# Loading x first and bringing the first modulation blocks in two batches, with GpSimd making the first weights' low parts

## The edit

Six things change, all before the fifth output group of the first projection.

1. x is loaded by SP behind `params` and ahead of the weights, and no longer by ACT.
2. The four first modulation blocks become two batches: blocks 0 and 2 (shift and scale of chunks 0 to 3), then 1 and 3. There are six batches in all in place of five, so one fold, one copy and some bias instructions more.
3. TensorE runs block 0, the norm's two matmuls, block 2, the fold, seven `keep_busy` matmuls, and then the lead groups. Block 1 stands ahead of chunk 2; block 3 and the second fold stand ahead of chunk 4. Six `keep_busy` matmuls of the norm are gone.
4. `split_norm` pauses after chunk 3 for the second copy, bias and gains.
5. GpSimd makes the low parts of the first three weight parts; DVE sums the squares in its place.
6. The first projection block is third in the stream and not fifth. Its first three parts are loaded behind the first two modulation blocks, the fourth behind all four.

```diff
-        ADA_BATCHES = [[(0, 0, 4)], [(0, 4, 12)], [(1, 0, 10)], [(1, 10, 12), (2, 0, 6)], [(2, 6, 12)]]
+        ADA_BATCHES = [[(0, 0, 1), (0, 2, 3)], [(0, 1, 2), (0, 3, 4)], [(0, 4, 12)], [(1, 0, 10)], [(1, 10, 12), (2, 0, 6)],
+                       [(2, 6, 12)]]
...
                         for k in range(kc - 2):
+                            if between:
+                                between(k)
...
-                    stream[-1][2] = len(parts)
+                    entry[2] = len(parts)
...
-            for _ in range(2):
-                ada_block()
-            norm("mix0", TOK, False, 6)
-            for _ in range(ADA_START - 2):
-                ada_block()
+            ada_block()
+            norm("mix0", TOK, False)
+            ada_block()
             ada_fold(0)
+
+            def second_half(k):
+                if k in (2, 4):
+                    ada_block()
+                if k == 4:
+                    ada_fold(1)
...
             load(params[:, :], dram["params"], "consts_in")
+            load(x[:, :, :], dram["x"], "x_in")
+            late = []
...
+                    late.append((n, at, size))
+                    continue
                 load(ring[n % RING][:, at:size], dram[name][blk][:, at:size], f"weights_in{n % RING}")
+                if n == ADA_START and late:
+                    m, at, size = late.pop()
+                    load(ring[m % RING][:, at:size], dram[stream[m][0]][stream[m][1]][:, at:size], f"weights_in{m % RING}")
...
-            load(consts[:, 0:N_C0], dram["c0"], "c0_in")
             split_until(PARTS)
-            split_norm("mix0", TOK, 0, 0)
+
+            def second_half():
+                ada_copy(1)
+                load(consts[:, 0:N_C0], dram["c0"], "c0_in")
+
+            split_norm("mix0", TOK, 0, 0, pause=second_half)
...
                 for c in range(DC + 1):
-                    if name == "mix0" and c == 1:
-                        split_until(PARTS)
...
+                    halted = pause and c == DC // 2
+                    if c < DC and not halted:
+                        scaled_chunk(c)
                     if c:
+                        low_chunk(c - 1)
+                    if halted:
+                        pause()
+                        scaled_chunk(c)
...
+            for c in range(1, DC - 1):
+                dve.wait_ge(*squared("mix0", c + 1))
+                if c > 1:
+                    dve.wait_ge(*summed("mix0", c - 1))
+                V.tensor_tensor(sq_sum, sq_sum, sq[:, c % 2, :], ALU.add).then_inc(sem("norm_added"), 1)
             norm_root("mix0", TOK)
             ada_bias(0)
-            ada_gains(0, 0)
-            split_norm("mix0", TOK, 0, 0)
+            ada_gains(0, 0, 0, 4)
+
+            def second_half():
+                ada_bias(1)
+                ada_gains(0, 0, 4, 8)
+
+            split_norm("mix0", TOK, 0, 0, pause=second_half)
...
-            add_squares("mix0", slice(0, TOK))
+            for q in range(PARTS):
+                pool.wait_ge(sem("w_hi_ready"), q + 1)
+                nc.gpsimd.tensor_tensor(split_part(w_lo, q), raw_part(q), split_part(w_hi, q).bitcast(F32), ALU.subtract)\
+                    .then_inc(sem("w_lo_ready"), 1)
```

More of the change, by code:

```diff
@@ L564, in part_used, with split_linear @@
                 parts[-1][3] = used[0]
-            def split_linear(name, blocks, hi, lo, width, tag, before=None, lead=False, after=None, idle=(0, 0), sides=False):
+            def split_linear(name, blocks, hi, lo, width, tag, before=None, lead=False, after=None, idle=(0, 0), sides=False, between=None):
                 rows, cols, _ = WEIGHTS[name]
@@ L800, in _ @@
                          lambda k, m: pe.wait_ge(sem("mix0_h"), k + 1) if m == 0 else None, lead=True, after=even_steps,
-                         idle=(7, 0))
+                         idle=(7, 0), between=second_half)
             stream.append(["even_in_a", 0, None])
@@ L1388, in split_until, with split_norm @@
                     A(split_part(w_hi, q), raw_part(q), ACT.Copy).then_inc(sem("w_hi_ready"), 1)
-            def split_norm(name, width, n, at):
+            def split_norm(name, width, n, at, pause=None):
                 for c in range(DC):
+                    if pause and c == DC // 2:
+                        pause()
                     for s in range(width // LAT):
@@ L1742, in ada_bias, with ada_gains @@
                 drained(dve, t)
-            def ada_gains(n, at):
+            def ada_gains(n, at, lo=0, hi=8):
                 g = par(f"norms{n}").rearrange("p (m s) -> p m s", s=SIDES)
-                link(V.scalar_tensor_tensor(out=gains[n][:, 8 * at:8 * at + 8, :],
-                                            in0=mod[n][:, 8 + 24 * at:16 + 24 * at, :], scalar=1.0,
-                                            in1=g[:, 8 * at:8 * at + 8, :], op0=ALU.add, op1=ALU.mult))
+                link(V.scalar_tensor_tensor(out=gains[n][:, 8 * at + lo:8 * at + hi, :],
+                                            in0=mod[n][:, 8 + 24 * at + lo:8 + 24 * at + hi, :], scalar=1.0,
+                                            in1=g[:, 8 * at + lo:8 * at + hi, :], op0=ALU.add, op1=ALU.mult))
             def norm_root(name, width):
@@ L1884, in attention @@
                             .then_inc(free((name, "o", c)), 1)
-            split = [0]
+            split = [PARTS]
             def split_until(end):
@@ new lines, in scaled_chunk @@
+                def scaled_chunk(c):
+                    if c >= 2:
+                        dve.wait_ge(sem(f"{name}_h"), c - 1)
+                    for s in range(sides):
+                        cols = slice(s * LAT, (s + 1) * LAT)
+                        V.scalar_tensor_tensor(out=sq[:, c % 2, cols], in0=x[:, c, cols],
+                                               scalar=gains[n][:, at // 3 + c, s:s + 1], in1=root[:, 0, cols],
+                                               op0=ALU.mult, op1=ALU.mult).then_inc(sem(f"{name}_m"), 1)
@@ new lines, in low_chunk @@
+                def low_chunk(c):
+                    for s in range(sides):
+                        cols = slice(s * LAT, (s + 1) * LAT)
+                        dve.wait_ge(sem(f"{name}_hi"), c * sides + s + 1)
+                        ins = V.scalar_tensor_tensor(out=h_lo[:, c, cols], in0=sq[:, c % 2, cols],
+                                                     scalar=mod[n][:, at + c, s:s + 1],
+                                                     in1=h_hi[:, c, cols].bitcast(F32),
+                                                     op0=ALU.add, op1=ALU.subtract)
+                        if s < sides - 1:
+                            link(ins)
+                    ins.then_inc(sem(f"{name}_h"), 1)
```

32 lines of the change are left out of this document (11 added, 21 removed).

## The program it belongs to

```python
def adaln(cond, w, b):
    m = jax.nn.silu(cond) @ w + b
    return jnp.split(m[:, None, :], 6, axis=-1)
...
sh1, sc1, g1, sh2, sc2, g2 = adaln(c, ada_w[i], ada_b[i])
csh1, csc1, cg1, csh2, csc2, cg2 = adaln(c_ctx[None, :], ada_w[i], ada_b[i])
h_lat = modulate(rms_norm(x, norm_mix[i]), sh1, sc1)      # h * (1 + scale) + shift
h_ctx = modulate(rms_norm(ctx, norm_mix[i]), csh1, csc1)
...
qa, ka, va, qb, kb, vb = jnp.split(hh @ w_in, EVEN_SPLITS, axis=-1)
```

## Baseline

| | us |
|---|---|
| median of 3 runs (1716.25 to 1718.52) | 1716.44 |
| profiled execution, its own time | 1720.01 |
| its span in the trace | 1718.2 |
| TensorE busy in the span | 1657.0 (96%) |
| VectorE, ScalarE, GpSimd busy | 931.6, 703.3, 200.7 |

### One profiled run, no edit

How to read it: one execution, slowest core, us unless ns; L and a number is a source line. 1 busy time by engine, 2 the same in 40 slices (tenths; PEclk the granted TensorE clock), 3 DMA queues, 4 the chain that set the end, 5 groups by cost and what they waited for, 6 DMA issues and landing times.

```text
span 1718.2 us, 27933 instructions
## 1 busy us (share of the span) xinstructions
PE 1657.0 (96%) x11130; PEld 1328.1 (77%) x11130; DVE 931.6 (54%) x1673; ACT 703.3 (41%) x1292; POOL 200.7 (12%) x245
## 2 busy tenths in 40 slices
PE   4999999999999999989999999999999999999997
PEld 2776446788888888644478999988679899999997
DVE  3545744554344434345664676676668766465554
ACT  3333655342323223223463554455331465344443
POOL 1011433200000000105111000010023400200001
PEclk9999999999999999999999999999999999999999
DMA  9223991422122222343313545543221444445441
GB/s 404 98 104 150 412 357 61 147 98 97 68 95 84 98 98 98 138 175 126 147 47 147 197 153 192 196 151 147 98 99 52 149 148 164 175 153 196 166 166 62
DMA packets 21328, 254.10 MB, mean 148 GB/s; under 512 B 2256, under 2 KB 4560, under 8 KB 5584
## 3 DMA queue, kind: packets, MB, share of 16 engines
q1 hardware_dynamic: 18144, 242.51, 37.4%
q10 hardware_dynamic: 3056, 9.82, 1.5%
HBM read 251.26 MB, written 1.05 MB: 147 GB/s over the span
## 4 chain that ended last, share of the span: by engine, by line
PE 87%; DVE 5%; ACT 3%; DMA 2%; issue 2%; POOL 1%; DVEq 0%; POOLq 0%; ACTq 0%; SPq 0%
PE bank L579 18%; PE bank L581 18%; PE bank L580 18%; PE bank L531 11%; PE bank L636 4%; PE bank L715 3%; PE bank L741 2%; PE bank L1105 2%; PE bank L723 2%; DMA weights<-in_ada 2%; PE bank L1078 1%; DVE w_lo L1895 1%; PE bank L690 1%; ACT w_hi L1388 1%; PE bank L698 1%
## 5 line engine op out<-in xcount | busy, mean ns | idle before, releaser
L1388 ACT ACTIVATE w_hi<-weights 128x1024 fp32r<-128x1024 f32 (+2 forms) x286 | 288.9, 1012 | 240.6 <-PE bank L581 238.4
L1895 DVE TENSOR_TENSOR w_lo<-weights,w_hi 128x1024 fp32r<-128x1024 f32 (+2 forms) x286 | 331.9, 1168 | 80.1 <-ACT w_hi L1388 76.9
L579 PE MATMUL bank<-h_hi,w_hi 128*128 128x256 f32 (+1 forms) x1024 | 339.5, 332 | 10.5 <-DVE h_lo L1916 6.2
L581 PE MATMUL bank<-h_hi,w_lo 128*128 128x256 f32 (+1 forms) x1024 | 336.1, 328 | 0.0
L580 PE MATMUL bank<-h_lo,w_hi 128*128 128x256 f32 (+1 forms) x960 | 311.1, 324 | 0.0
L579 PEld LDWEIGHTS bank<-h_hi,w_hi 128*128 128x128 f32 x1024 | 193.5, 189 | 35.7 <-issue 13.9
L581 PEld LDWEIGHTS bank<-h_hi,w_lo 128*128 128x128 f32 x1024 | 193.5, 189 | 18.6
L580 PEld LDWEIGHTS bank<-h_lo,w_hi 128*128 128x128 f32 x960 | 181.5, 189 | 15.4
L579 PE MATMUL bank<-mlp_hidden_hi,w_hi 128*128 128x512 f32 (+1 forms) x512 | 173.5, 339 | 0.9 <-DVE w_lo L1895 0.6
L580 PE MATMUL bank<-mlp_hidden_lo,w_hi 128*128 128x512 f32 (+1 forms) x512 | 173.1, 338 | 0.0
L581 PE MATMUL bank<-mlp_hidden_hi,w_lo 128*128 128x512 f32 (+1 forms) x512 | 173.0, 338 | 0.0
(11 more groups left out here) (305 smaller groups left out, 2800.0 us busy)
## 6 DMA issues: line engine op xcount, KB each, us to landing
weights<-in_ada SPq DMA_DIRECT2D x36, 2048.0 KB, 9.5
weights<-in_mlp_up SPq DMA_DIRECT2D x16, 2048.0 KB, 7.7
weights<-in_mlp_down SPq DMA_DIRECT2D x16, 2048.0 KB, 7.6
weights<-in_ffn_in SPq DMA_DIRECT2D x11, 2048.0 KB, 7.6
weights<-in_in SPq DMA_DIRECT2D x8, 2048.0 KB, 7.6
weights<-in_gate SPq DMA_DIRECT2D x6, 2048.0 KB, 7.6
weights<-in_ffn_out SPq DMA_DIRECT2D x8, 1408.0 KB, 6.3
weights<-in_even_in SPq DMA_DIRECT2D x3, 2048.0 KB, 12.9
```

Source lines behind the costliest of these rows:

```text
L579: mm(out, wh, hi(k), start=k == 0, stop=False)
L581: return mm(out, wl, hi(k), start=False, stop=k == kc - 1)
L1388: A(split_part(w_hi, q), raw_part(q), ACT.Copy).then_inc(sem("w_hi_ready"), 1)
L1895: V.tensor_tensor(split_part(w_lo, q), raw_part(q), split_part(w_hi, q).bitcast(F32), ALU.subtract)\
```

## A guess before measuring

TensorE bounds the kernel from 66.5 us on; before that it waits for loads and operands. Fifth group at 77.7, plus 2.9 for the clock, less 66.5, gives 14.1 us more: 1730.5 us, range 1722 to 1735.

## On the chip

Change in run time: +0.72%.

The changed kernel took 1729.12 us (median of 4 runs, 1727.77 to 1730.08), the kernel before 1717.48 beside it (4 runs). The ratio is 1.0072, with a 95% interval of 1.0060 to 1.0085: slower by about 12 us, where 14.1 were forecast. The profiled execution took 1728.84 us (span 1727.1), 8.8 more than that of before.

A forecast was written before the change was run, and what follows sets the result against it.

The forecast's parts named there:

- x and the norm: At the start: x lands at 10 us, block 0 at 15.4, reciprocal ends at 25.3; gains ready 8.4 us earlier.
- GpSimd's low parts: First three weight parts: each 128x1024 subtraction on GpSimd takes 2.35 us, bounds 1.9 to 2.55.
- Taking turns: Before the first product: GpSimd and VectorE alternate, holding each other up; first product at 34.9 us, 5.6 earlier.
- The pause: After chunk 3: TensorE idles 3.6 us for bias, gains and scalings; first group closes at 64.0, 6.7 us later.
- The late load: Before the fifth group: second block's load waits for the fourth low part; start at 77.7, TensorE idle 4.5 us.
- The clock: After each of three TensorE idle times: half clock costs 2.9 us, with bounds 1.5 to 3.5.
- the start's loss goes into the time one for one: From 66.5 us to the end TensorE bounds the kernel, so the start's gain or loss carries over in full.
- the first: Around the low parts: engines hardly disturb each other; first product at 28.5, 6.8 us more, 1723.2; chance 0.13.
- the second: At the two later gaps: the clock holds; 8.3 us more, 1724.7; chance 0.12.
- the third: At the start: x is no earlier, landing at 15.5, since loads share the same engines; 1732.9; chance 0.03.
- The fourth: Engines hardly disturb each other and the clock holds in later gaps; first close 53.8; 1717.4, the same; chance 0.06.
- The fifth: Before the fifth group: second block lands within 3.2 us of issue; at best 1712.9, faster; chance 0.04.

The follow-up runs named there:

- early load: Changed kernel, with SP issuing three quarters of the second weight block once GpSimd's three low parts are made: 1723.94 us, ratio 1.0045.
- the two runs on the low parts: Changed kernel with its three low parts back on VectorE: 1726.45 us; kernel before with its three low parts moved to GpSimd: 1719.18 us.
- by the order: Changed kernel with only block 1 moved right behind the first fold, load rule kept: 1722.99 us, ratio 1.0042.

## Afterwards

### Why the prediction was right, and where it was off

The verdict, the order of events and each of the three gaps were as forecast; the time is 1.4 us below the 1730.5 named, which is in part luck, as the sum below shows. Step by step:

- **x and the norm**: forecast x at 10, block 0 at 15.4, the reciprocal's end at 25.3. x landed at 8.88, 7.7 us after its issue; block 0 was ready at 13.90, and the reciprocal ended at 23.80. From the norm's matmul on it was 6.3 us for the 6.2 forecast. The step's durations held; its loads came 1.5 us early.
- **GpSimd's low parts**: 2.40 us on the mean for the 2.35 forecast (the estimate from the Trainium skill, "GPSIMD Engine Reference", section 3, was 2.25). The row at 104.94 in the earlier trace rows that the prediction reads as a sum is a product; the sum behind it, at 105.75 in that trace, took 0.73 us as well.
- **Taking turns**: in the changed kernel this step failed. GpSimd did not let VectorE in between its second and third low part; its three ran in 7.07 us, where the turns made 7.7, and the half scaling waited for two of them, not one. It was so in three more profiles (4.88 us in each). In the three others with GpSimd's low parts VectorE did get in between, and they ran in 7.17 to 7.30 us; what decides it is open. It mattered little, since under either order the work ends behind the third low part: 0.6 us of the 2.1 by which the first product came before 34.9. The rule of the Trainium skill ("SBUF — State Buffer", Who interferes with whom), that the second waits out the whole instruction, agrees with the 1.55 us gains and with the halves that waited for one low part; the 4.89 us are more than it says.
- **The pause**: the idle time was 3.16 us for the 3.6 forecast; the first group closed at 61.51, not 64.0: 2.1 us of that from the earlier first product, 0.4 from the shorter pause.
- **The late load**: issued 3.5 us after the close, landed 7.6 later, stall 4.15: forecast 3.5, 7.7 and 4.5. Its cause, the buffer of the first projection block, is shown by two runs (by an early load and by order).
- **The clock**: half of 5.6, 6.1 and 3.4 us, so 2.8, 3.1 and 1.7, for three times 2.9. The last was too large by 1.2.

By these rows the start costs 8.6 + 1.7 = 10.3 us, where the sum said 14.1; the instruction of the earlier trace rows shows 10.1. Some 2.6 of the difference are the earlier loads, the missing turns and the shorter pause, 1.2 the third clock term. The measured 12 us is more than 10.3; the fourth block of the earlier trace rows landed late in the profile of before, by some 1.4 us beside three later runs of its order, which goes that way. So two errors met: the sum was 3.8 us too large, and the start that it was made against was a late one.

That the start's loss goes into the time one for one holds only roughly in the two profiles. A load that SP issued at 705.75 before comes at 717.60, 11.9 us later, with no half clock in either profile since the start; the growth from 10.1 is not explained. The difference is 8.8 at the end: before had half clock at 838 and 1237, 10.2 us in all, the changed kernel 3.4 at 1277.

Of the rivals, the first fell with the two runs on the low parts, the second with the half clock after both later gaps, the third with x at 8.88. The fourth fell with the first two. The fifth, a load that isn't late, was made true by the early load and by the order: alone it gives 1723 to 1724, and not the 1712.9 worked out for it together with the first two, since the other costs stay.

The best version is the one at 1711.11 us: x first, half of the modulation blocks first, the rest moved up ahead of the third chunk, low parts on VectorE. It is 0.33% faster than the kernel before and 1.0% faster than the change. Of the 0.33% some 0.16% could be had in the old order, by filling its idle time (1714.03 us). In the start the two stand at 95.78 and 98.98, so the order, moved up, is worth some 3 us there; by the ratios their intervals touch.

### What to carry to other kernels

When a block is moved in the order of a ring of buffers, ask whose buffer the next load inherits: here the same order of work with one block moved turned a load issued at 65 us into one issued at 26. Before a second engine is given work to relieve the first, see whether the two hold each other up while the first has something urgent to do. And an idle time of TensorE was, in most of these runs, paid again in half clock after it, so gaps should be summed with what follows them. An edit worth 2 us is read better where it acts, in the profile, than from whole times whose intervals are as wide; and the kernel before should be given the same remedy before an order is credited with it.

### What the runs showed of the hardware that was not expected

- GpSimd's subtractions, ready one behind the other, kept a waiting VectorE instruction out for two whole ones in four profiles: 4.88 to 4.89 us for one of 0.44, in two kernels. In three other profiles VectorE got in after one, with 2.58 us for the same scaling in one of them.
- The same stall of 4.2 us was followed by 3.4 us at half clock in one kernel and by 6.8 in another, which differ ahead of it. The same gap of 3.58 us before the first product was followed by half clock until 46.3 before and until 42.8 with x first.
- An idle time of 3.33 us, behind a modulation block and `keep_busy`, left the clock at 1.00 in the fastest run; 3.58 in the earlier trace rows halved it, and so did the 3.16 behind the second fold of the changed kernel. The length of the gap alone does not decide.
- Late stretches of half clock (near 220, from 750 to 850 and from 1230 to 1280 us) differ between runs in place and length, from 3.4 to 14 us, with TensorE's work there unchanged; their cause was not sought.
